# A finished head's norm spread over more steps of the scan in a gated DeltaNet / RG-LRU layer

## The edit

Nothing is computed otherwise; three pieces stand at later places in the streams. On ScalarE the root of a head's mean square (`own_norm`) moves from k = 1 to k = 2, where it still stands ahead of `level64`, and the scaling (`own_scale`) from k = 2 to k = 4, ahead of `value_silu(s + 1, 1)`. Between k = 2 and k = 4 lie the two solutions of round 1. On VectorE the reciprocal (`own_out`) moves from k = 2 to k = 3, behind the third value tap and ahead of `level64`; `own_mean` stays at k = 1.

```diff
@@ ScalarE, beside(s, k) @@
                     if k == 1 and more:
                         level32_second(s + 1)
-                    if k == 1 and s > 1:
+                    if k == 2 and s > 1:
                         own_norm(s - 2)
-                    if k == 2 and s > 1:
+                    if k == 4 and s > 1:
                         own_scale(s - 2)
                     if k == 2 and more:
                         level64(s + 1)
@@ VectorE, beside(s, k) @@
                     if k in (1, 2, 3) and more:
                         value_taps(s + 1, 1, k)
-                    if k == 2 and s > 1:
+                    if k == 3 and s > 1:
                         own_out(s - 2)
                     if k == 3 and more:
                         level64(s + 1)
```

## The program it belongs to

```python
def gated_rmsnorm(o, z, w):
    of = o.astype(jnp.float32)
    y = of * lax.rsqrt(jnp.mean(of * of, axis=-1, keepdims=True) + EPS)
    return (y * w.astype(jnp.float32) * jax.nn.silu(z.astype(jnp.float32))).astype(o.dtype)

def step(state, xs):                      # gated delta rule, chunk by chunk
    q_i, k_i, u_i, w_i, attn_i, gc_i = xs
    v_new = u_i - jnp.einsum('bhcd,bhde->bhce', w_i, state)
    o_i = (jnp.einsum('bhcd,bhde->bhce', q_i * jnp.exp(gc_i)[..., None], state)
           + jnp.einsum('bhcj,bhje->bhce', attn_i, v_new))
    ...
    return state, o_i

...
y_dn = gated_rmsnorm(o, dn_z.reshape(B_, S_, DN_HEADS, DN_HEAD_V), dn_norm_w)
y = jnp.concatenate([y_lru.reshape(B_, S_, LRU_WIDTH), y_dn.reshape(B_, S_, DN_VALUE_DIM)], axis=-1)
return x + jnp.einsum('bse,ed->bsd', y, w_out)
```

## Where the time went without the edit

| what | value |
|---|---|
| time, median of 3 runs | 601.28 us (600.91 to 603.51) |
| the profiled execution: its time, the span of its slowest core | 605.05 us, 603.4 us (core 7; the others 594.6 to 598.7) |
| PE busy / DVE / ACT / POOL of the span | 89% / 66% / 54% / 44% |
| slots 2 to 5 (431 to 535 us): PE busy, granted clock | 94.8 of 104 us, 1.00 |
| ScalarE idle before the scaling (L944), 7 times | 10.8 us |
| ScalarE idle before the root (L954), 7 times | 14.3 us |
| PE waiting for the level-64 copy (L916), from 350 us on, 5 times | 3.4 us |
| PE key turns (L1696) waiting for VectorE's level-64 copy (L1313), from 350 us on, 6 times | 3.3 us |

### One profiled run, no edit

The page is one execution under the profiler, slowest core; times in us unless marked ns, Lnnn a source line. Parts: engine busy times, 40 slices in busy tenths (PEclk is TensorE's granted clock), DMA queues, the critical chain, the costliest instruction groups (busy, mean ns, idle before and its releaser), DMA issues.

```text
span 603.4 us, 8680 instructions; the slowest of 8 cores (594.6 to 603.4 us)
## 1 busy us (share of the span) xinstructions
PE 537.3 (89%) x3266; PEld 414.3 (69%) x3266; DVE 397.5 (66%) x685; ACT 326.1 (54%) x532; POOL 266.2 (44%) x221
## 2 busy tenths in 40 slices
PE   2669999989999979998999998999989989898994
PEld 1235777778788768775777666777777777676763
DVE  1897478748878999677999959534535435444432
ACT  3633456545664571676777746353453544546652
POOL 0765343242435267898888844430101101103562
PEclk9779999989999999999999989799999999999998
DMA  8502336415452503403121010103112121302530
GB/s 207 195 0 71 105 108 181 136 50 183 158 182 73 193 36 65 134 31 117 40 73 53 1 43 21 31 34 87 45 42 61 35 78 51 106 1 70 175 105 35
DMA packets 38601, 51.49 MB, mean 85 GB/s; under 512 B 25568, under 2 KB 27040, under 8 KB 38560
## 3 DMA queue, kind: packets, MB, share of 16 engines
q1 hardware_dynamic: 38560, 50.94, 27.8%
HBM read 47.22 MB, written 3.70 MB: 84 GB/s over the span
## 4 chain that ended last, share of the span: by engine, by line
PE 51%; DVE 16%; POOL 10%; ACT 8%; DMA 7%; issue 6%; SPq 1%; DVEq 0%; ACTq 0%; POOLq 0%
PE pp L1562 15%; PE pp L1584 9%; POOL w_lo L625 6%; PE pair L1600 4%; PE pp L1710 3%; PE pair L1664 3%; DMA w_raw<-in_w_q 3%; DVE work L1110 3%; ACT w_hi L731 3%; PE pair L1791 3%; DVE work L1174 2%; PE pair L1931 2%; PE pair L1913 2%; DMA work<-in_w_q 2%; DMA keys<-in_wab 2%
## 5 line engine op out<-in xcount | busy, mean ns | idle before, releaser
L625 POOL TENSOR_TENSOR w_lo<-w_raw,w_hi 128x1024 fp32r<-128x1024 f32 x28 | 68.0, 2428 | 177.7 <-ACT w_hi L731 177.7
L1562 PE MATMUL pp<-hT_hi,w_hi 128*128 128x512 f32 x256 | 105.8, 413 | 7.8 <-DVE hT_lo L1118 3.7
L1562 PE MATMUL pp<-hT_hi,w_lo 128*128 128x512 f32 x256 | 101.0, 394 | 0.0
L1562 PE MATMUL pp<-hT_lo,w_hi 128*128 128x512 f32 x256 | 100.6, 393 | 0.0
L1562 PEld LDWEIGHTS pp<-hT_hi,w_hi 128*128 128x128 f32 x256 | 48.4, 189 | 28.0 <-issue 7.9
L1331 DVE SCALAR_TENSOR_TENSOR work<-work,eglast,pair 128x128 f32<-128x128 f32 x48 | 15.9, 343 | 76.4 <-PE pair L1938 76.4
L1584 PE MATMUL pp<-hT_hi,w_hi 128*128 128x512 f32 x128 | 55.6, 434 | 3.3 <-DVE work L1174 2.1
L1562 PEld LDWEIGHTS pp<-hT_lo,w_hi 128*128 128x128 f32 x256 | 48.5, 190 | 10.8 <-issue 1.7
L1562 PEld LDWEIGHTS pp<-hT_hi,w_lo 128*128 128x128 f32 x256 | 48.5, 190 | 10.3
L1584 PE MATMUL pp<-hT_hi,w_lo 128*128 128x512 f32 x128 | 54.6, 426 | 0.0
L731 ACT ACTIVATE w_hi<-w_raw 128x1024 fp32r<-128x1024 f32 x36 | 37.9, 1053 | 28.8 <-PE pp L1562 14.4
(11 more groups left out here) (255 smaller groups left out, 1295.2 us busy)
## 6 DMA issues: line engine op xcount, KB each, us to landing
grams<-in_xT SPq DMA_DIRECT2D x8, 512.0 KB, 12.4
w_raw<-in_w_k SPq DMA_DIRECT2D x8, 512.0 KB, 4.7
w_raw<-in_w_z SPq DMA_DIRECT2D x8, 512.0 KB, 4.1
work<-in_w_z SPq DMA_DIRECT2D x8, 512.0 KB, 3.9
work<-gc_rows SPq DMA_DIRECT2D x8, 512.0 KB, 5.1
w_raw<-in_w_x SPq DMA_DIRECT2D x8, 512.0 KB, 4.2
w_raw<-in_w_v SPq DMA_DIRECT2D x8, 512.0 KB, 3.7
w_raw<-in_w_o SPq DMA_DIRECT2D x8, 512.0 KB, 3.6
```

The source lines that it names most:

```text
L625: nc.gpsimd.tensor_tensor(w_lo[buf][:], w_raw[RAWS[unit][0]][:], w_hi[buf][:].bitcast(F32), ALU.subtract).then_inc(lo_split[buf], 1)
L1562: mm = nc.tensor.matmul(dst[:, cols], w[buf][:, d * P:(d + 1) * P], h[:, d, cols], start=(r == 0), stop=(r == PASSES * KT - 1))
```

## A guess before measuring

TensorE's in-order stream, busy about nine tenths of the time, was taken to set the pace in slots 2 to 6. Five gains of 1.0 us less 0.7 us in slot 8 gave 601.28 - 4.3 = 597.0 us, range 595.0 to 599.6.

## On the chip

The kernel needs nearly the same time, 0.41% less.

| | before | after |
|---|---|---|
| time, median of 20 runs | 602.44 us (600.91 to 606.28) | 600.74 us |
| ratio | | 0.9959, 95% interval 0.9941 to 0.9976 |
| profiled execution: its time, span of its slowest core | 605.05 us, 603.4 us | 600.69 us, 599.1 us |
| TensorE waiting for the level-64 copy, 5 times before | 3.4 us | none |

The kernel is 0.41% faster (0.24 to 0.59%), about 2.5 us; 4.3 us had been forecast, and 600.74 us lies outside the range of 595.0 to 599.6 us. The medians are of all 20 runs and differ by 1.7 us, while the ratio leaves out two runs of the changed kernel (625.37 and 645.22 us) in which the cores of one die had a lower clock.

What follows compares the result with a forecast made beforehand.

Steps and rivals of the forecast that it cites:

- nothing in slot 7: Slot 7, after the slots where the wait was priced: no gain expected from the change.
- 0.7 us given back in slot 8: Slot 8: head 6's turn waits for the scaling behind chunk 3's weight copy, coming about 0.6 to 0.8 us late.
- the wait and its price: Slots 2 to 6: ScalarE's 2.44 us idle before scaling; norm costs 1.16 us a slot, less 0.15 for the reciprocal.
- slot 6 counted like slots 2 to 5: Slot 6: the same 1.0 us gain as in each of slots 2 to 5, within 5.0 us together.
- the shorter gaps only uncover VectorE's own chain: Rival: slots 2 to 6 gain nothing, late turns in slots 7 and 8; about 602.8 us; within 0.5% had 0.19.

## Review

### Why the prediction was right about the wait and wrong about the size

The forecast was 597.0 us, 4.3 us faster: 1.0 us in each of slots 2 to 6 of the scan (5.0 us), nothing in slot 7, 0.7 us given back in slot 8. Measured was 0.41% (0.24 to 0.59), about 2.5 us. Per core, from the sum that ends slot 1 to the end, the profiled executions take 175.3 us before (mean of 8) and 173.1 after, 2.2 us less: 4.3 us gained in slots 2 to 5, 2.1 lost in slot 6 on the mean of the cores, 0.7 gained in slot 7, nothing in slot 8, and 0.7 lost behind the last slot.

**Main cause.** The gain is that of ScalarE no longer waiting 2.44 us for VectorE's reciprocal ahead of the level-64 copy that TensorE needs: slots 2 to 5 went from 109.4 to 105.1 us on every core. Much of it was lost again in slot 6, which took 26.2 us on all 8 cores instead of 23.6 (on 6 cores) or 25.6 (on 2): there a GpSimd subtraction held VectorE's mean of the norm for 2.31 us instead of 0.15, and TensorE's clock fell to half on every core.

**Right: the wait and its price.** The prediction read from a slot with a finished head against one without that the norm costs 1.16 us a slot, and took off 0.15 us for the moved reciprocal. Measured were 1.1 us in slots 2 to 4 and 0.95 us in slot 5; the reciprocal cost 0.07 us on the chain. With the scaling alone moved, the root and the reciprocal left in place, slots 2 to 5 took 26.2 us each instead of 27.35. The two other moves of the change are not needed for the gain.

**Wrong: slot 6 counted like slots 2 to 5.** This is the step that failed. Forecast was 1.0 us gained, measured 2.6 us lost against a core with a full clock. Three things make it up:

- The wait that went: 1.2 us gained. With the scaling alone moved, the core whose clock did not fall took 22.40 us in slot 6 instead of 23.60.
- The held mean: 2.15 us lost. From slot 5 on, ScalarE's stream holds weight copies of the output projection. Moving the root one step later let the copy of slot 6 pass ahead of it, GpSimd's subtraction of the same weights followed at once and began 0.08 us before VectorE's mean; the mean took 2.31 us instead of 0.15. With the root alone moved, slot 6 took 25.75 us instead of 23.60 at a clock of 1.00 on all 8 cores. With nothing added to the changed kernel but a wait that keeps GpSimd behind the mean, the mean took 0.15 us again and slot 6 24.0 us instead of 26.2. The prediction asked of each moved instruction what waits for it, and not what now overtakes it.
- The clock: a fall of 3.4 us cost 1.6 us. TensorE's granted clock fell to 0.50 (1.2 GHz instead of 2.4) inside slot 6 on 8 of 8 cores, before on 2 of 8. It fell some 6 us into the slot, within 0.4 us of the start of the held mean, after TensorE had run the 32- and 64-wide matmuls of the inverse's levels and the turns. With the change made in slots 2 to 5 alone, slot 6 had the order of before and no held mean, and the clock still fell on 8 of 8; with the root alone moved, which leaves the slot's beginning where it was within 0.2 us, it fell on none in spite of the held mean. So the fall came with the change in slots 2 to 5, by which slot 6 begins 4.3 us earlier. That the earlier beginning is the cause, and not the shorter slots ahead of it, is not shown: no run moved one without the other. Price: 24.0 against 22.4 us for the same instructions on two cores of one execution, with the scaling alone moved.

The sum is 23.6 - 1.2 + 2.15 + 1.6 = 26.15 us against 26.2 measured, but its last two terms are not independent. In the changed kernel the clock stayed down for 6.8 us on all 8 cores, and for 3.4 us on all 8 once GpSimd was kept behind the mean: the held mean did not bring the fall, yet it went with a longer one. Where the clock fell for 6.8 us without a held mean, on one core of the kernel that has the change but the root at its old place in slots 6 to 8, slot 6 took 25.6 us, 3.2 us more than the 22.4. Hold and long fall together cost 26.2 - 22.4 = 3.8 us, less than 2.15 + 3.2; so they overlap. That TensorE waited through part of the low clock, and so paid little for it there, fits this but was not tested. What the runs show is the step from 22.4 to 24.0 us by a short fall, and from 24.0 to 26.2 us by the hold with the longer fall.

**Smaller misses.** Slot 7 gained 0.7 us where nothing was expected (16.37 to 15.70 us). The root alone gave 0.2 us of it and the scaling alone nothing, so it takes both; why was not tested. Slot 8 lost nothing where 0.7 us was expected: the turn of head 6 did wait 0.54 us for the scaling, but the slot kept its 15.0 us. With the root at its old place and the scaling late, slot 8 took 15.2 us, so the late scaling costs 0.2 us there, and the root alone moved gave the same 0.2 us back (14.9 us). The prediction counted the whole wait of that turn as time of the slot. Behind the last slot the changed kernel took 11.1 us instead of 10.4, at a granted clock of 0.67 in the first 10.5 us on one core; with GpSimd kept behind the mean it took 10.2 us, at 0.93 on one core. The prediction had no term for this 0.7 us. The root's input was forecast to be ready at the root's new place; in slot 2 ScalarE still waited 2.73 us for the mean there, which cost nothing, as the level-64 copy behind the root still ended 2.2 us before TensorE wanted it.

**The other side.** The rival that "the shorter gaps only uncover VectorE's own chain" did not happen: from the second read to the key turns slots 2 to 4 took 6.0 us each, within 0.1 us of slot 1, which has no norm.

**The held mean and the clock.** The Trainium skill, page "SBUF — State Buffer", section "SBUF: two separate sides", states that VectorE and GpSimd share one pair of ports under an exclusive lock, which a VectorE operation with two SBUF inputs needs when GpSimd reads SBUF, and that the loser waits for the whole instruction. The trace agrees: the mean has two SBUF inputs and took 2.31 us until GpSimd's 2.37 us were over, while a reciprocal with one input took 0.15 us inside a GpSimd subtraction in the kernel before:

```profile
545.89 2.35 POOL L630 TENSOR_TENSOR hT_hi<-w_raw,hT_hi 128x1024 fp32r<-128x1024 f32 x1 [7.03 <-ACT hT_hi L742]
...
546.72 0.15 DVE L1349 RECIPROCAL small<-small 128x1 f32<-128x1 f32 x1
```

The page "TensorE: Matmul & The Clock Gate" of the Trainium skill, section "What's actually happening", says that the gate sets the clock by how busy TensorE has lately been. The profile's busy column did not announce the fall: in the changed kernel TensorE was busy 2.88 of the 3.40 us before it, and with the root alone moved it was busy only 2.39 of 4.30 us after the held mean and kept its full clock.

### What to carry to other kernels

When an instruction moves down a stream, list what now passes ahead of it and follow that to the other engines: here a weight copy passed the root, and GpSimd's subtraction behind it made an operation of 0.15 us take 2.31 us. A gain measured in repeated slots holds only for slots with the same streams; price the odd ones, where other work joins, by their own rows. And make the smallest move that removes the wait: the scaling alone gave the whole gain in slots 2 to 5 and no collision (0.54% faster, 0.27 to 0.80, against 0.41% for the whole change; the intervals overlap).

### What was not expected of the hardware

A 128x1 VectorE operation took 2.31 us behind a 128x1024 GpSimd subtraction that began 0.08 us earlier, on 8 of 8 cores. In slot 5 a milder form shows: of VectorE's three edge taps, also with two SBUF inputs, the first took 0.35 us instead of 0.22 under the end of GpSimd's subtraction.

Whether TensorE's clock falls in a stretch can hang on what lies ahead of that stretch, though its own instructions stay the same. Slot 6 with the order of before fell on 2 of 8 cores before, and on 8 of 8 when slots 2 to 5 were each about 1 us shorter and it began 4.3 us earlier; this is one execution of each kernel.
